# Weight units of 1 MB read as two runs of 4096 B per partition from two planes, in place of one run of 8192 B

**Profile.** One profiled execution on the slowest core, in us unless ns is written; L12 is line 12 of the kernel. 1 busy time (PEld: TensorE's weight loads), 2 busy tenths in 40 slices (PEclk: granted clock), 3 DMA queues, 4 the chain that ended last, 5 costly groups with the idle time before them and its releaser, 6 DMA issues.

```text
span 1077.8 us, 11268 instructions; the slowest of 8 cores (1070.3 to 1077.8 us)
## 1 busy us (share of the span) xinstructions
PE 798.4 (74%) x3410; PEld 599.9 (56%) x3410; DVE 848.2 (79%) x609; ACT 555.1 (52%) x518; POOL 128.4 (12%) x64
## 2 busy tenths in 40 slices
PE   3401369888898979888998777987777777767676
PEld 1201238767686766666777666665555555544454
DVE  3699778788788777988886798887777777777777
ACT  2202030242412227668767776876666666666665
POOL 0197342000020112240000000000000000000000
PEclk9755559989988989999998998999999999999999
DMA  8989869999999999999999999999999999999994
GB/s 276 337 304 299 299 213 318 337 341 342 331 339 342 341 335 330 340 341 329 337 341 338 333 340 343 324 340 344 333 334 344 342 332 342 339 339 324 341 345 154
DMA packets 49449, 350.35 MB, mean 325 GB/s; under 512 B 5488, under 2 KB 6384, under 8 KB 7024
## 3 DMA queue, kind: packets, MB, share of 16 engines
q1 hardware_dynamic: 49392, 349.64, 96.3%
HBM read 349.10 MB, written 0.52 MB: 324 GB/s over the span
## 4 chain that ended last, share of the span: by engine, by line
DMA 47%; PE 15%; DVE 13%; issue 11%; ACT 8%; POOL 4%; SPq 1%; POOLq 0%; DVEq 0%; ACTq 0%
DMA raw<-weights 37%; DMA raw<-ada 10%; DVE w_lo L968 7%; ACT w_hi L721 6%; PE bank L560 5%; PE bank L561 4%; DVE acc L930 4%; POOL xr L407 2%; PE bank L462 1%; PE bank L574 1%; POOL acc L390 1%; PE bank L684 1%; ACT h_hi L741 1%; SPq L361 1%; DVE acc L927 1%
## 5 line engine op out<-in xcount | busy, mean ns | idle before, releaser
L968 DVE TENSOR_TENSOR w_lo<-raw,w_hi 128x2048 fp32r<-128x2048 f32 x229 | 528.5, 2319 | 148.7 <-ACT w_hi L721 139.7
L721 ACT ACTIVATE w_hi<-raw 128x2048 fp32r<-128x2048 f32 x229 | 436.7, 1913 | 334.6 <-DMA raw<-weights 297.7
L560 PE MATMUL bank<-w_hi,st_h 128*128 128x512 f32 x544 | 228.4, 420 | 80.3 <-DVE w_lo L968 74.5
L930 DVE SCALAR_TENSOR_TENSOR acc<-raw,cact,acc 128x1024 f32<-128x1024 f32 x168 | 220.9, 1369 | 26.9 <-DMA raw<-ada 26.9
L561 PE MATMUL bank<-w_lo,st_h 128*128 128x512 f32 x544 | 216.6, 398 | 0.0
L560 PEld LDWEIGHTS bank<-w_hi,st_h 128*128 128x128 f32 x544 | 103.3, 190 | 136.6 <-issue 117.2
L488 PE MATMUL bank<-w_hi,h_hi 128*128 128x512 f32 x272 | 115.5, 425 | 28.9 <-DVE w_lo L968 28.8
L561 PEld LDWEIGHTS bank<-w_lo,st_h 128*128 128x128 f32 x544 | 103.5, 190 | 20.0 <-issue 1.0
L490 PE MATMUL bank<-w_lo,h_hi 128*128 128x512 f32 x272 | 113.5, 417 | 0.0
L489 PE MATMUL bank<-w_hi,h_lo 128*128 128x512 f32 x272 | 113.4, 417 | 0.0
L560 PE MATMUL bank<-w_hi,st_u 128*128 128x512 f32 x176 | 73.7, 419 | 39.1 <-DVE w_lo L968 38.8
(11 more groups left out here) (172 smaller groups left out, 655.0 us busy)
## 6 DMA issues: line engine op xcount, KB each, us to landing
raw<-weights SPq DMA_DIRECT2D x231, 1024.0 KB, 22.1
raw<-ada SPq DMA_DIRECT2D x96, 1024.0 KB, 14.2
xin<-x_t SPq DMA_DIRECT2D x4, 1024.0 KB, 20.3
raw<-weights SPq DMA_DIRECT2D x4, 256.0 KB, 23.0
att<-att SPq DMA_DIRECT2D x1, 576.0 KB, 11.2
out<-result SPq DMA_DIRECT2D x4, 128.0 KB, 12.0
core<-core SPq DMA_DIRECT2D x1, 226.0 KB, 30.0
cols<-cols SPq DMA_DIRECT2D x1, 80.0 KB, 2.8
```

Source lines behind the costliest of these rows:

```text
L560: mm(o, lhsT=cut(st, k, P), rhs=cut(w_hi[w % HI_RING], j, UN), start=k == 0, stop=False)
L721: do(dst[:], src[:], ACT.Copy).then_inc(hi_done, 1)
L930: v.scalar_tensor_tensor(out=dst, in0=src, scalar=c, in1=dst, op0=ALU.mult, op1=ALU.add).then_inc(ada_mac, 1)
L968: v.tensor_tensor(dst[:], src[:], hi[:].bitcast(F32), ALU.subtract).then_inc(lo_done, 1)
```

**Starting point.**

- time, median of 3 runs: 1091.06 us (1089.68 to 1093.84)
- span of the profiled execution, slowest core: 1077.8 us (the 8 cores: 1070.3 to 1077.8)
- moved by DMA on that core: 350.35 MB in 49449 packets, 325 GB/s over the span
- busy: TensorE, VectorE, ScalarE, GpSimd: 74%, 79%, 52%, 12%
- chain of waits that ended last: DMA 47%, TensorE 15%, VectorE 13%, issue 11%, ScalarE 8%, GpSimd 4%

**Computes.**

```python
mod = c_act @ w_ada[l] + b_ada[l]                       # 2048 x 12288
h = rms_norm(x, norm1_w[l]) * (1.0 + scale1) + shift1
proj = h @ w_in[l]                                      # queries, keys, values, gates
y_a = swa_sink_attention(q_a, k_a, v_a, swa_sinks[l]) @ w_o_swa[l]
y_f = forgetting_attention(q_f, k_f, v_f, log_f) @ w_o_fox[l]
merged = jax.nn.sigmoid(g_a) * y_a + jax.nn.sigmoid(g_f) * y_f
x = x + gate1 * (merged @ w_out[l])
h2 = rms_norm(x, norm2_w[l]) * (1.0 + scale2) + shift2
g, u = jnp.split(h2 @ w_ffn_in[l], 2, axis=-1)
x = x + gate2 * ((jax.nn.silu(g) * u) @ w_ffn_out[l])
```

**Patch.** On the host each unit is rearranged into two planes of 512 KB: plane 0 holds the first 1024 values of every partition's row, plane 1 the last 1024. The DMA for a unit reads both planes, so that each partition's row comes as two runs of 4096 B from places 512 KB apart, and lands in SBUF as before. The pieces of the last unit are taken from the planes too; their runs stay 2048 B long.

```diff
 UNIT = UK * UN
+RUN = UNIT // 2
...
                     for j in range(UK):
-                        sp.dma_start(cut(raw[slot], j, UN), src[:, j * UN:(j + 1) * UN]).then_inc(last_landed[j], 16)
+                        part, o = j // 2, j % 2 * UN
+                        sp.dma_start(cut(raw[slot], j, UN), src[part, :, o:o + UN]).then_inc(last_landed[j], 16)
                 else:
-                    sp.dma_start(raw[slot][:], src).then_inc(raw_landed[slot], 16)
+                    sp.dma_start(by_k(raw[slot][:], RUN), src.rearrange("two p n -> p two n")
+                                 ).then_inc(raw_landed[slot], 16)
...
+def in_runs(t):
+
+    return np.ascontiguousarray(t.reshape(-1, P, 2, RUN).transpose(0, 2, 1, 3))
...
-    shared = {"cols": np.ascontiguousarray(params), "wf": np.ascontiguousarray(wf), "ada": np.ascontiguousarray(ada),
-              "weights": np.ascontiguousarray(stream)}
+    shared = {"cols": np.ascontiguousarray(params), "wf": np.ascontiguousarray(wf), "ada": in_runs(ada),
+              "weights": in_runs(stream)}
```

**Estimate beforehand.** The prediction took the stream of weight units through the full DMA engines as the bound from about 400 to 1060 us. With 0 us for packets and 0 to 1 us for longer issue it forecast 1092 us, between 1083 and 1108 us.

**After the run.** New time over old: 1.0161, so slower.

The changed kernel takes 1108.35 us (1107.28 to 1114.75), the kernel before 1090.82 us with the run beside it: 17.5 us or 1.6% slower, ratio 1.0161 with a 95% interval of 1.013 to 1.0192. All cores share it: their spans are 1103.3 to 1106.9 us. The traced execution of the kernel before, 1077.8 us, is shorter than any of its 19 timed runs beside the experiments (slowest core 1084.5 to 1091.6 us). The two traced spans lie 29 us apart, so the traces overstate the loss.

What follows compares the result with a forecast made beforehand.

Steps and rivals of the forecast that it cites:

- That the DMA engines bound the kernel: From about 400 to 1060 us the stream of weight units sets the pace; engines 99.5% busy, 3.1 us a unit.
- runs shorter than 4096 B show no price of their own: At the end of the kernel, 593 packets between 512 B and 8 KB also move at 21 GB/s per engine.
- the term of 0 us for packets: In the weight stream, 256 packets of 4096 B per unit instead of 128 of 8192 B add 0 us.
- The rate looks like one set by bytes: In the weight stream, bytes rather than packet count set the rate, 21 GB/s per engine for large and short packets.
- The longer issue on SyncE: Describing twice the runs takes 0.8 us in every 3.1 us, off the path; 0 to 1 us at the start.
- The strongest other side that the prediction named: Over some 900 us of streaming, two places 512 KB apart cut 337 to 329 GB/s: 1113 us; chance of slower 0.29.

**Why the prediction was wrong.**

The prediction was no change, 1092 us in a range of 1083 to 1108 us; the changed kernel took 1108.35 us, 1.6% more than before. The main cause is a fixed time of 9 ns that a DMA engine spends on every packet, that is, on every contiguous run, beside its bytes. Each weight unit of 1 MB became 256 packets instead of 128, 8 more for each of the 16 engines, or 72 ns of the about 3.09 us that a unit takes, in a kernel whose engines were 99.5% busy. With runs of 4096 B from one place the loss was the same (1106.23 against 1090.06 us), with four runs of 2048 B it was 62.9 us (1153.00 us), and with whole rows of 8192 B from two places there was none (1085.85 us).

- **That the DMA engines bound the kernel: right.** The prediction had it from about 400 us on; their share is 1.00 already from 200 us. In the first 200 us, at a share of 0.90, the changed kernel moves 292 GB/s against 294. The 58.8 MB that the kernel before moves there leave 291 MB or 277 units, and 277 x 72 ns = 20 us is the estimate by the fixed time, against 17.5 us measured for the changed kernel and 16.2 us for 4096 B from one place. For runs of 2048 B, 277 x 24 x 9 ns = 60 us stand against 62.9 us. The rates of the traces would give more: 327 in place of 337 GB/s over 277 units is 26 us. Why the kernel loses less isn't shown. Part of it may be the stretch from 420 to 560 us: there two other traced kernels with 8192 B runs, whole rows from two places and a ring of 8 buffers, move 329 and 328 GB/s on the mean of the 8 cores, only 1% more than the changed kernel (325); the trace of the kernel before has 334.
- **The step that failed: "runs shorter than 4096 B show no price of their own", and with it the term of 0 us for packets.** In its place the runs showed 17.5 us for the changed kernel, and 16.2 us for runs of 4096 B from one place. The prediction divided the time of stretches by packet counts and found 21 GB/s per engine for large and for short packets. It took the large ones' mean, 0.387 us, from 560 to 1045 us and applied it from 1040 to 1062 us, where the short ones came out as a small remainder, 49 of 341 engine-us: 1% in the large ones' mean shifts it by 6%. By the packet records of that later stretch the large ones took 0.377 us, and the short ones 55 us: 19.1 GB/s per engine against 21.7, so a price of short packets was there. By single packets it was plain in the trace of before: medians of 84 ns for 2048 B and 309 ns for 8192 B (64% of these take 309 ns to within 3 ns), so four short ones take 336 ns. The Trainium skill, in "DMA: Bandwidth & Descriptors", section "Why small descriptors are slow (HBM only)", states a fixed overhead of about 3 cycles per packet, so that 256 B, at 32 B to a cycle, take 11 cycles. The trace agrees that the overhead is fixed, but not on its size: by that page's 32 B to a cycle, the measured 27.3 GB/s make a cycle 1.17 ns, so 3 cycles would be an estimate of 3.5 ns, where the trace shows 9 ns.
- **"The rate looks like one set by bytes": wrong.** If bytes alone had set the rate, the 9 ns would have been hidden in the waiting, the time that packets take beyond their median. The waiting did not shrink: 610 ns per unit and engine before, 608 ns with 4096 B from one place (means of 8 cores). It adds to the packets' own time, so every ns of theirs counts.
- **The longer issue on SyncE: right that it is no cause of the loss, wrong in size.** Twice 0.41 us was forecast for each unit; it became 2.75 us from 560 to 1045 us, since SyncE is held there most of the time (at the least the instruction takes 367 ns, against 327 before). That is backlog: with a ring of 8 buffers in place of 10, so with fewer units in flight (20.5 us from issue to landing, against 23.1 in the changed kernel), the kernel before still moved 337 GB/s and took 1092.64 us (1090.06 with 10 buffers), and from 200 to 370 us, where SyncE waits for buffers as long as before, the rate fell from 339 to 326 GB/s.
- **The strongest other side that the prediction named: near in size, wrong in cause.** It had 1113 us by a rate 2.4% lower, because two places 512 KB apart would suit the memory badly. The rate fell by 3.0%, but two places alone cost no time (1085.85 us).

Left open: why whole rows from two places came out 0.3% faster than the kernel before (ratio 0.9968, 0.9952 to 0.9984), what holds SyncE when a unit has 256 runs, and in which part of a packet's way the 9 ns are spent.

**What to carry to other kernels.**

Where the DMA engines are full, count packets as well as bytes: a layout that halves the contiguous run pays a fixed time per packet, here 9 ns, once more for the same bytes. That is 2.9% of the least packet time when 8192 B are halved (9 of 309 ns) and 5.7% when 4096 B are (9 of 159 ns). Read that price from the medians of single packets of several sizes, not from bytes over busy time, whose mean hides it under waiting. When the chain of waits names the queue that issues, look whether the engines behind it are idle before calling it the cause.

**What the runs showed of the hardware beyond that.**

- A packet's least time is 9 ns + bytes / 27.3 GB/s for the sizes measured from 4 to 8192 B (among them medians of 9, 27, 46, 84, 159, 178 and 309 ns for 4, 512, 1024, 2048, 4096, 4608 and 8192 B). The packets of 4 B, 16 for each DMA, take 9 ns, no longer than the fixed part.
- SyncE is held in issuing when units of more runs are queued: a median of 2391 ns with 256 runs, 328 ns with 128. It is not held from 200 to 370 us, where the ring has 6 buffers. Where it is held, fewer units are in flight: 23.1 us from issue to landing, and 17.2 us with 512 runs, against 26.7 us.
- With all cores streaming, the time of packets beyond their medians was 610 ns per unit and engine for 8192 B and 608 ns for 4096 B from one place (means of 8 cores, 560 to 1000 us).
